# Gathering 64-token groups of x, without the groups that are padding, and a new order of the blocks on the cores

**Profiler page.** The page is one execution under the profiler, slowest core; times in us unless marked ns, Lnnn a source line. Parts: engine busy times, 40 slices in busy tenths (PEclk is TensorE's granted clock), DMA queues, the critical chain, the costliest instruction groups (busy, mean ns, idle before and its releaser), DMA issues.

```text
span 431.5 us, 8989 instructions; the slowest of 8 cores (425.1 to 431.5 us)
## 1 busy us (share of the span) xinstructions
PE 367.2 (85%) x3852; PEld 250.9 (58%) x3852; DVE 162.9 (38%) x399; ACT 107.4 (25%) x217; POOL 70.2 (16%) x83
## 2 busy tenths in 40 slices
PE   4899999999998999853776581789789999999994
PEld 4677777778656767710222160567676667676731
DVE  3548454225342142110302550595533343443411
ACT  2204004000254010000001021367463333333420
POOL 0003000000000000000100236213214444444000
PEclk8899999999999999967566677699899999999998
DMA  7999999999999999999999999999999999999992
GB/s 214 321 334 352 359 343 343 349 343 339 346 337 346 347 344 339 343 340 345 352 334 348 309 342 324 344 336 338 343 335 330 305 330 345 331 343 339 330 311 81
DMA packets 16526, 141.75 MB, mean 329 GB/s; under 512 B 3153, under 2 KB 3699, under 8 KB 4343
## 3 DMA queue, kind: packets, MB, share of 16 engines
q1 hardware_dynamic: 6718, 82.23, 55.6%
q0 software_dynamic: 9472, 57.80, 39.8%
q10 hardware_dynamic: 296, 1.14, 0.8%
HBM read 150.21 MB, written 0.26 MB: 349 GB/s over the span
## 4 chain that ended last, share of the span: by engine, by line
PE 61%; DMA 26%; DVE 5%; ACT 3%; another core or an unknown queue 2%; issue 1%; SPq 1%; DVEq 0%; POOLq 0%; ACTq 0%
DMA ring<-in_weights 20%; PE ps L661 15%; PE ps L999 11%; PE ps L648 6%; PE ps L1011 6%; DMA ring<-in_v_tab,swapped 6%; PE ps L1084 4%; PE ps L880 3%; PE ps L902 2%; PE ps L1020 1%; PE ps L805 1%; PE ps L795 1%; DVE first L1494 1%; SPq L379 1%
## 5 line engine op out<-in xcount | busy, mean ns | idle before, releaser
L661 PE MATMUL ps<-xg,ring 128*128 128x256 f32 x320 | 73.7, 389 | 6.2 <-DMA ring<-in_weights 5.7
L661 PEld LDWEIGHTS ps<-xg,ring 128*128 128x128 f32 x320 | 61.1, 194 | 18.6 <-DMA ring<-in_weights 6.3
L999 PEld LDWEIGHTS ps<-consts,ring 128*128 128x128 f32 x480 | 53.8, 145 | 25.8 <-issue 17.4
L999 PE MATMUL ps<-consts,ring 128*128 128x128 f32 x480 | 63.0, 284 | 6.4 <-ACT conv L589 3.3
L444 POOL DMA_INDIRECT ring<-in_u_tab,wanted x26 | 25.7, 989 | 40.9 <-PE ps L999 18.3
L648 PE MATMUL ps<-ring,uq 128*32 128x256 f32 x256 | 22.5, 516 | 11.3 <-DMA ring<-in_weights 10.5
L589 ACT ACTIVATE vx<-ps 128x512 f32<-128x512 f32 x44 | 24.7, 600 | 28.6 <-PE ps L999 25.4
L1084 PE MATMUL ps<-ring,vx 128*32 128x512 f32 x224 | 29.2, 603 | 0.5 <-DMA ring<-in_v_tab,swapped 0.5
L1556 DVE COPY conv<-ps 128x512 f32<-128x512 f32 x22 | 15.2, 692 | 35.3 <-PE ps L999 33.6
L589 ACT ACTIVATE conv<-ps 128x512 f32<-128x512 f32 x42 | 23.8, 600 | 16.7 <-PE ps L999 14.4
L423 POOL IOTA rs_row<- 128x128 f32 x1 | 0.2, 233 | 168.9 <-DVE uq L1431 168.9
(11 more groups left out here) (320 smaller groups left out, 441.9 us busy)
## 6 DMA issues: line engine op xcount, KB each, us to landing
ring<-in_weights SPq DMA_DIRECT2D x37, 2048.0 KB, 32.5
ring<-in_x_t SPq DMA_DIRECT2D x4, 512.0 KB, 11.2
ring<-in_weights SPq DMA_DIRECT2D x2, 1024.0 KB, 12.5
conv<-in_subkeys ACTq DMA_DIRECT2D x1, 1024.0 KB, 14.1
ring<-in_u_tab,wanted POOLq DMA_INDIRECT x26
ring<-in_v_tab,swapped POOLq DMA_INDIRECT x21
hops<-uq POOLq DMA_DIRECT2D x8, 32.0 KB, 9.8
out<-vx SPq DMA_DIRECT2D x2, 128.0 KB, 1.8
```

The costliest lines, as they stand in the source:

```text
L661: last = pe.matmul(ps[:, m % 2, 0:W], slab(n)[:, c * P:(c + 1) * P], xg[:, c, :], start=(c == 0), stop=(c == NC - 1))
L999: last = pe.transpose(ps[:, turn_bank(4 * at + q), i * P:(i + 1) * P], row(m)[:, c * P:(c + 1) * P], ident)
```

**Starting point.**

| | before |
|---|---|
| time, median of 3 | 432.05 us |
| the profiled execution: its own time | 433.29 us |
| its span on the slowest core (core 1) | 431.5 us |
| spans of the other cores | 425.1 to 429.9 us |
| TensorE busy | 367.2 us (85%) |
| VectorE, ScalarE, GpSimd busy | 162.9, 107.4, 70.2 us |
| moved by the DMA engines of the core | 141.75 MB, mean 329 GB/s |
| largest shares of the chain of waits | TensorE 61%, DMA 26% |

**Task.**

```python
hn = rms_norm(x, attn_norm[l])
proj = hn @ w_in[l]
q, k, v, z, xbc, dt_raw = jnp.split(proj, splits, axis=-1)
att = moba_attention(q, k, v, rel_bias)              # causal, 8 heads of 128
att = rms_norm(att, attn_out_norm[l])
xbc = jax.nn.silu(causal_dwconv(xbc, conv_w[l], conv_b[l]))
...
y = ssd(xs, dt, a, b_ssm, c_ssm, d_skip[l])          # causal scan over the tokens
y = rms_norm(y * jax.nn.silu(z), ssm_out_norm[l])
x = x + jnp.concatenate([att, y], axis=-1) @ w_out[l]
x = x + peer_ffn(rms_norm(x, ffn_norm[l]), peer_wq[l], peer_subkeys[l], peer_u[l], peer_v[l])
return rms_norm(x, final_norm)
```

**Modification.** x is laid out as four groups of 64 tokens ("ages") instead of four quarters of the channels. The newest group comes with a plain transfer. For the three older ones GpSimd issues gathers whose row numbers come from a new input, `x_rows`; a group that is padding throughout has numbers beyond the bound, so that nothing is fetched and the zeros of a memset stay. Blocks 0 and 1 so fetch no older group, blocks 2 and 3 one, blocks 4 and 5 two, blocks 6 and 7 all three. The first tile waits for all groups, the sums of squares are reduced group by group into one row, more products on ones are put before the first tile (28 instead of 13), and the blocks go to the cores in another order.

```diff
+BLOCK_OF_CORE = (0, 7, 1, 6, 2, 5, 3, 4)
+AGE, AGES = 64, W // 64
+SKIPPABLE = AGES - 1
+AWAY = SKIPPABLE * P
+AGE_ORDER = [SKIPPABLE, *range(SKIPPABLE)]
...
-        xt = ring[:, RING - 2:RING, :].rearrange("p a (c s) -> p (a c) s", s=W)
+        xt = ring[:, RING - 2:RING, :].rearrange("p a (b c s) -> p (a b) c s", c=NC, s=AGE)
...
+            newest = xt[:, AGES - 1, :, :].rearrange("p c s -> p (c s)")
+            sp.dma_start(newest, x_t[AGES - 1]).then_inc(x_landed[AGES - 1], 16)
             for n in range(2):
-
-                for k in ((0,), (1, 2, 3))[n]:
-                    quarter = xt[:, 4 * k:4 * k + 4, :].rearrange("p c s -> p (c s)")
-                    sp.dma_start(quarter, in_partitions(x_t[k])).then_inc(x_landed[k], 16)
                 alone = weights[0, n * (P // 2):(n + 1) * (P // 2), :].rearrange("p (b d) -> (p b) d", b=2)
...
+            pool.memset(xt[:, SKIPPABLE - 1, :, :], 0.0).then_inc(age_cleared[SKIPPABLE - 1], 1)
+            pool.wait_ge(ages_landed, 16)
+            for n in range(SKIPPABLE):
+                pool.wait_ge(age_cleared[n], 1)
+                pool.indirect_dma_start(
+                    out=xt[:, n, :, :].rearrange("p c s -> p (c s)"), out_offset=None,
+                    in_=x_t.rearrange("a p d -> (a p) d"),
+                    in_offset=bass.IndirectOffsetOnAxis(ap=ages[:, n:n + 1], axis=0), bounds_check=AWAY - 1,
+                    oob_is_err=False).then_inc(x_landed[n], 16)
...
+            act.dma_start(ages[:, :], x_rows).then_inc(ages_landed, 16)
...
-            for n in range(4):
+            for n in AGE_ORDER:
                 act.wait_ge(x_landed[n], 16)
-                act.activation(sq[:, 4 * n:4 * n + 4, :], xt[:, 4 * n:4 * n + 4, :], ACT.Square).then_inc(sq_ready, 1)
+                act.activation(sq[:, :, n * AGE:(n + 1) * AGE], xt[:, n, :, :], ACT.Square).then_inc(sq_ready, 1)
...
-                    if m == 0 and c % 4 == 0:
-                        pe.wait_ge(xg_ready, c // 4 + 1)
+                    if m == 0 and c == 0:
+                        pe.wait_ge(xg_ready, AGES)
...
-                    for c in range(2):
-                        last = pe.matmul(ps[:, 2, 0:W], ones[:, :], sq[:, c, :], start=(c == 0), stop=(c == 1))
-                    last.then_inc(ssq_ready, 1)
+                    pe.matmul(ps[:, 2, 0:W], ones[:, :], tmp_row[:, :], start=True, stop=True).then_inc(ssq_ready, 1)
...
-            keep_busy(13)
+            keep_busy(28)
...
+            for n in range(SKIPPABLE - 1):
+                dve.memset(xt[:, n, :, :], 0.0).then_inc(age_cleared[n], 1)
...
-            for n in range(4):
+            for n in AGE_ORDER:
                 dve.wait_ge(x_landed[n], 16)
-                dve.tensor_tensor(xg[:, 4 * n:4 * n + 4, :], xt[:, 4 * n:4 * n + 4, :],
-                                  smalls[:, G1 + 4 * n:G1 + 4 * n + 4].unsqueeze(2).broadcast_to([P, 4, W]),
+                dve.tensor_tensor(xg[:, :, n * AGE:(n + 1) * AGE], xt[:, n, :, :],
+                                  smalls[:, G1:G1 + NC].unsqueeze(2).broadcast_to([P, NC, AGE]),
                                   ALU.mult).then_inc(xg_ready, 1)
-            for c in range(2, NC, 2):
-                dve.wait_ge(sq_ready, c // 4 + 1)
-                ins = dve.tensor_tensor(sq[:, 0:2, :], sq[:, 0:2, :], sq[:, c:c + 2, :], ALU.add)
...
+            for at, n in enumerate(AGE_ORDER):
+                dve.wait_ge(sq_ready, at + 1)
+                if at == SKIPPABLE:
+                    settle()
+                ins = dve.tensor_reduce(tmp_row[:, n * AGE:(n + 1) * AGE],
+                                        sq[:, :, n * AGE:(n + 1) * AGE].rearrange("p c s -> p s c"), AX_X, ALU.add)
...
-    for core in range(CORES):
-        window = x[core * TO:core * TO + W]
-        here = (np.arange(W) >= OWN - core * TO)
+    for block in BLOCK_OF_CORE:
+        window = x[block * TO:block * TO + W]
+        here = (np.arange(W) >= OWN - block * TO)
...
+            "x_rows": np.where(here.reshape(AGES, AGE).any(axis=1)[:SKIPPABLE], np.arange(AWAY).reshape(SKIPPABLE, P).T,
+                               AWAY).astype(np.uint32),
```

More of the change, by code:

```diff
@@ L109, in bucket_selectors, with layer @@
     return (bucket[None, :] == np.arange(BUCKETS + 1)[:, None]).astype(np.float32)
-def layer(nc, x_t, weights, w_dt, smalls_in, key_mask, rel_bias, selectors, gains_in,
+def layer(nc, x_t, x_rows, weights, w_dt, smalls_in, key_mask, rel_bias, selectors, gains_in,
           subkeys, u_tab, v_tab, out):
@@ L174, in layer @@
         spare = sb("spare", [P, 5])
+        ages = sb("ages", [P, SKIPPABLE], U32)
         eps = sb("eps", [P, 1])
@@ L263, in layer @@
         ps = ctx.enter_context(nc.psum_tensor("ps", [P, 8, 512], F32))
-        x_landed = [sem(f"x_landed{n}") for n in range(4)]
+        x_landed = [sem(f"x_landed{n}") for n in range(AGES)]
+        ages_landed = sem("ages_landed")
+        age_cleared = [sem(f"age_cleared{n}") for n in range(SKIPPABLE)]
         smalls_landed = sem("smalls_landed")
@@ L390, in _ @@
                     sp.wait_ge(x_own_ready, 1)
-                    sp.wait_ge(xg_ready, 4)
-                    sp.wait_ge(sq_ready, 4)
+                    sp.wait_ge(xg_ready, AGES)
+                    sp.wait_ge(sq_ready, AGES)
                 if n >= HELD:
@@ L721, in between @@
                         for j in range(J):
-                            last = pe.matmul(ps[j * TO:(j + 1) * TO, 3, i * P:(i + 1) * P], xt[:, 4 * j + i, OWN:W], ident,
+                            last = pe.matmul(ps[j * TO:(j + 1) * TO, 3, i * P:(i + 1) * P], xt[:, AGES - 1, 4 * j + i, AGE - TO:AGE], ident,
                                              start=True, stop=True)
@@ L1214, in _ @@
             dve.wait_ge(smalls_landed, 16)
-            for n in range(4):
+            for n in AGE_ORDER:
                 dve.wait_ge(x_landed[n], 16)
-                dve.tensor_tensor(xg[:, 4 * n:4 * n + 4, :], xt[:, 4 * n:4 * n + 4, :],
-                                  smalls[:, G1 + 4 * n:G1 + 4 * n + 4].unsqueeze(2).broadcast_to([P, 4, W]),
+                dve.tensor_tensor(xg[:, :, n * AGE:(n + 1) * AGE], xt[:, n, :, :],
+                                  smalls[:, G1:G1 + NC].unsqueeze(2).broadcast_to([P, NC, AGE]),
                                   ALU.mult).then_inc(xg_ready, 1)
-            for c in range(2, NC, 2):
-                dve.wait_ge(sq_ready, c // 4 + 1)
-                ins = dve.tensor_tensor(sq[:, 0:2, :], sq[:, 0:2, :], sq[:, c:c + 2, :], ALU.add)
-                if c < NC - 2:
-                    link(ins)
+            for at, n in enumerate(AGE_ORDER):
[4 more added lines that the diff above has]
+                                        sq[:, :, n * AGE:(n + 1) * AGE].rearrange("p c s -> p s c"), AX_X, ALU.add)
+                if at < SKIPPABLE:
+                    chained(ins)
                 else:
@@ L1727 @@
     in_maps = []
-    for core in range(CORES):
-        window = x[core * TO:core * TO + W]
-        here = (np.arange(W) >= OWN - core * TO)
+    for block in BLOCK_OF_CORE:
+        window = x[block * TO:block * TO + W]
+        here = (np.arange(W) >= OWN - block * TO)
         in_maps.append(shared | {
-            "x_t": np.ascontiguousarray(window.T.reshape(4, 4, P // RUN, RUN, W).transpose(0, 3, 2, 1, 4).reshape(4, P, 4 * W)),
+            "x_t": np.ascontiguousarray(window.T.reshape(NC, P, AGES, AGE).transpose(2, 1, 0, 3).reshape(AGES, P, NC * AGE)),
+            "x_rows": np.where(here.reshape(AGES, AGE).any(axis=1)[:SKIPPABLE], np.arange(AWAY).reshape(SKIPPABLE, P).T,
+                               AWAY).astype(np.uint32),
             "smalls_in": np.ascontiguousarray(np.concatenate(
@@ L1737 @@
     nc = bacc.Bacc("TRN2", target_bir_lowering=False, num_devices=CORES)
-    order = ("x_t", "weights", "w_dt", "smalls_in", "key_mask", "rel_bias", "selectors", "gains_in",
+    order = ("x_t", "x_rows", "weights", "w_dt", "smalls_in", "key_mask", "rel_bias", "selectors", "gains_in",
              "subkeys", "u_tab", "v_tab")
-    args = [nc.dram_tensor("in_" + n, in_maps[0][n].shape, F32, kind="ExternalInput").ap() for n in order]
+    args = [nc.dram_tensor("in_" + n, in_maps[0][n].shape, U32 if n == "x_rows" else F32, kind="ExternalInput").ap()
+            for n in order]
     out = nc.dram_tensor("out", (P, 512), F32, kind="ExternalOutput").ap()
@@ L1743 @@
     r = run_bass_kernel_spmd(nc, [{"in_" + n: m[n] for n in order} for m in in_maps], core_ids=list(range(CORES)))
-    rows = [r.results[c]["out"].reshape(J, TO, D // J).transpose(1, 0, 2).reshape(TO, D) for c in range(CORES)]
+    rows = [r.results[BLOCK_OF_CORE.index(b)]["out"].reshape(J, TO, D // J).transpose(1, 0, 2).reshape(TO, D)
+            for b in range(CORES)]
     return np.concatenate(rows, axis=0).reshape(1, W, D)
```

**Predicted.** It took DMA transfers as the bound, so the slowest core's bytes set the end: 1.6 to 2.3 us off 432.05 us, the early delay absorbed by TensorE's waits, giving 430.1 us, range 428.0 to 432.6 us.

**Outcome.** New time over old: 1.0183, so slower.

The changed kernel takes 440.63 us (median of 6 runs, 438.82 to 444.22) against 431.75 us before (6 runs). The ratio is 1.0183, with a 95% interval of 1.016 to 1.0206: about 8 us slower. The profiled execution took 441.74 us.

A forecast was written before the change was run, and what follows sets the result against it.

The forecast's parts named there:

- So the end follows the bytes that a core has to move: Transfers, not TensorE, limit each core; a group of x is 1.53 us at 343 GB/s, three dropped groups 4.6 us.
- Block 7, which drops nothing, becomes the slowest: Block 1 was slowest at 431.5 us; less 4.6 us, block 7 becomes slowest at 429.9 us, a gain of 1.6 us.
- forecast at 426.9 to 429.2 us: Block 1: 426.9 us after dropping three groups, or 429.2 us if paired cores share one memory limit, saving 2.3 us each.
- the first tile (7.2 us) to begin near 17 us and the second near 24 us, some 3 us later: Start of TensorE's products: the first waits for every group of x; before, the second tile began at 21.22 us.
- the clock could be down: TensorE's first tiles: the delay would exceed some 3 us if the clock is down after the wait; no size given.
- TensorE's waits after 170 us should take that up, since the transfers have pairs queued ahead: Late in the kernel, TensorE's waits (34.31 of 52 us worked on core 1) absorb the first tiles' some 3 us delay.
- A way to a slower end: Gathers' 4 KB rows and late start hold up blocks 6 and 7's weights some 4 us: 434 us; slower by over 0.5%, 0.16.

**Why the prediction was wrong.**

It forecast 430.1 us, within 428.0 to 432.6 us; the kernel took 440.63 us, 1.0183 times the time of before.

The main cause: the gathers that bring the three older groups of x share the 16 DMA engines with megabytes of queued weights and get about one packet in per packet of weights, which has 15.7 KB (143 against 143 packets in 6.0 us on one core). They land at 22 to 37 us on the core with block 7 and at 15 to 28 us on a core where every row is skipped. On the core with block 7 TensorE's first two tiles of products then end at 55.2 us, against 28.4 us on the slowest core before. TensorE frees its first slabs of weights that late, the ring's 14 places for them are full, and the DMA engines stand still, from 50 to 58 us entirely. Core 1 had moved 19.8 MB by 62 us before the change (319 GB/s) and 15.2 MB after (245 GB/s): 4.6 MB, or 13 us at 343 GB/s. At the end core 1 took 8.4 us longer than before, and block 7, which was on core 7 before, 10.0 us. With plain transfers in place of the gathers the ratio was 1.0014; with the weights held back until the gathers had landed it was 1.0045; with plain transfers and TensorE held until 40.7 us by other products it was 1.028.

Point by point:

- "So the end follows the bytes that a core has to move" was right where the bytes flow. With the three older groups left out on every core, and no gather, the kernel took 0.9918 times the time of before, 3.6 us less (2.1 to 5.0 us by the interval); the forecast for such a core was 4.6 us.
- "Block 7, which drops nothing, becomes the slowest": block 7 was the slowest in the profiled execution, but at 439.9 us and not 429.9 us. Block 1, which fetches none of the older groups and was forecast at 426.9 to 429.2 us, took 438.9 us, since each skipped row is still a packet that waits its turn. What a core paid did not follow what it fetched: block 0, which fetches none, took 430.3 us (428.0 before) with its first two tiles done at 46.7 us, and block 6, which fetches all, took 430.0 us (428.7 before) with them done at 47.4 us. The cores that took 435.3 to 439.9 us had them done at 50.5 to 55.2 us.
- The step that failed first was the delay of TensorE: "the first tile (7.2 us) to begin near 17 us and the second near 24 us, some 3 us later". The first began at 38.47 us, and the second ended 27 us later than before. The estimate stands without a sum, and it has no term for the turns that a gather waits: three gathers of 9 packets per engine, behind some 0.75 us each, are 20 us. Nor has it one for the row numbers, which took 6.62 us on core 1. That the clock could be down it did name: after the long wait TensorE was granted 0.50 of its clock from 21 to 44 us (1.2 GHz), so that the first two tiles took 16.76 us, against 13.98 us at full clock (2.4 GHz) in the kernel held back by other products until 40.7 us. That is 2.8 us of the 27.
- The second: "TensorE's waits after 170 us should take that up, since the transfers have pairs queued ahead". That holds for a small delay only. In three kernels without gathers, the two tiles ending at 35.0 us on core 1 cost nothing that can be measured, at 44.5 us half a per cent, at 54.7 us 2.8%. TensorE did make up for part of its delay (it worked 47.09 of the 52 us from 170 to 222 us on core 1, instead of 34.31). But the transfers can be at most 14 slabs ahead of TensorE, so they had stood still as well, and a wait for transfers cannot take up what the transfers have lost.
- A way to a slower end was named, the gathers holding up the weights by some 4 us, but it was turned around: the weights held up the gathers, and only then the late TensorE the weights. With the weights held back, a gather landed within 4.7 to 7.8 us of its issue on cores 0 and 1, instead of 9.6 to 26.1 us.

What stays open: whether the order of the blocks is worth anything by itself, which no run changed alone; with it in and plain transfers the ratio was 1.0014. Why the gathers landed later on some cores than on others with the same or fewer bytes is not shown either. The two kernels whose TensorE was held back by other products had a higher granted clock (0.94 to 0.96, against 0.91 to 0.94), so what the same delay costs at the changed kernel's clock is known only from the changed kernel itself. And in the changed kernel the gap appears in the transfers where SyncE, before it sends the seventh pair of weights, waits until TensorE has transposed the core's own tokens. With that wait left out the ratio was 1.0149 (1.0092 to 1.0205) and core 1 had moved the same 38.6 MB by 130 us; a small part in the total cannot be ruled out.

**What to carry to other kernels.**

Send it first and hold the bulk back until it lands, or use a plain transfer. A kernel that is bound by transfers through a ring forgives a late start only as far as the ring reaches ahead; past that, a delay of the consumer is a gap in the transfers (here half a per cent at 16 us of delay, 2.8% at 26 us).
